# A quarter of each V row of the first two token blocks is added by GpSimd instead of VectorE

## The diff under test

GpSimd adds the last four of the sixteen column tiles of a V row (512 of 2048 columns) to `x2`, in two operations: the V row's part times the weight, in place, and then the sum. It does so three steps behind the gathers that it begins. VectorE's `add_row` takes the other twelve tiles. A V buffer is free when both have read it (`v_used` and the new `v_part`). GpSimd's part of the 256 steps is written out, where a loop stood. A semaphore of GpSimd's own is renamed and also orders its product before its sum.

```diff
@@ -79,6 +79,8 @@
 US, VS = 2, 4
 SLOTS = 4
 LAG = 2
+
+VT = 3 * KT // 4
 
 
 TURN_AT = (0, 11, 22, 33, 43, 52, 61, 70, 78)
@@ -337,13 +339,12 @@
-        const_step = sem("const_step")
+        pool_step = sem("pool_step")
...
@@ -423,6 +424,7 @@
         v_ready = [sem(f"v_ready{s}") for s in range(VS)]
         u_used = sem("u_used")
         v_used = sem("v_used")
+        v_part = sem("v_part")
         act_done = sem("act_done")
         w_ready = sem("w_ready")
         diag1_ready = sem("diag1_ready")
@@ -577,7 +579,43 @@
                             pool.indirect_dma_start(out=v_rows[s], out_offset=None, in_=v_tab[0], in_offset=at)\
                                 .then_inc(v_sems[s], 16)
 
-            gathers(PH, idx_ready, idx_cur, u_row, u_ready, u_used, 0, v_row, v_ready, v_used, 0)
+            def add_part(U, b, k):
+
+                s = k % VS
+                pool.wait_ge(w_ready, U * TOP + (k + 1))
+                pool.wait_ge(v_ready[s], U * (16 * TOP // VS) + 16 * (k // VS + 1))
+                pool.wait_ge(v_part, U * TOP + (k + VS))
+                dst = x2[:, VT:KT, b * P:b * P + P]
+                part = by_tile(v_row[s])[:, VT:KT, :]
+                G.tensor_scalar(part, part, act_w[:, k:k + 1], None, ALU.mult).then_inc(pool_step, 1)
+                pool.wait_ge(pool_step, 4 + U * TOP + (k + 1))
+                G.tensor_tensor(dst, part, dst, ALU.add).then_inc(v_part, 1)
+
+            def issue(U, k):
+
+                at = bass.IndirectOffsetOnAxis(ap=idx_cur[:, U % 2, k:k + 1], axis=0)
+                s = k % US
+                hold(pool, u_used, U * TOP + (k + 1), pool_passed)
+                pool.indirect_dma_start(out=u_row[s], out_offset=None, in_=u_tab[0], in_offset=at)\
+                    .then_inc(u_ready[s], 16)
+                s = k % VS
+                pool.wait_ge(v_part, U * TOP + (k + 1))
+                hold(pool, v_used, U * TOP + (k + 1), pool_passed)
+                pool.indirect_dma_start(out=v_row[s], out_offset=None, in_=v_tab[0], in_offset=at)\
+                    .then_inc(v_ready[s], 16)
+
+            for U in range(2 * PH):
+                hold(pool, idx_ready, U + 1, pool_passed)
+                for k in range(TOP):
+                    s = U * TOP + k
+                    issue(U, k)
+                    if s >= VS - 1:
+                        s -= VS - 1
+                        add_part(s // TOP, s // P, s % TOP)
+            for k in range(TOP - VS + 1, TOP):
+                add_part(2 * PH - 1, 1, k)
+            pool.wait_ge(v_part, STEPS + VS)
+
             gathers(PH // 2, idx_ready, idx_cur, u3_row, u2_ready, u2_used, 0, v_row, v_ready, v_used, STEPS, 2 * PH)
             gathers(PH // 2, idx2_ready, idx_cur2, u2_row, u2_ready, u2_used, PH * TOP, v2_row, v2_ready, v2_used, 0)
 
@@ -966,6 +1004,7 @@
             dve.sem_inc(out2["free"], 4)
             dve.sem_inc(u_used, US)
             dve.sem_inc(v_used, VS)
+            dve.sem_inc(v_part, VS)
             dve.sem_inc(mix_free, 2)
 
 
@@ -1302,7 +1341,8 @@
                 dve.wait_ge(v_ready[s], U * (16 * TOP // VS) + 16 * (k // VS + 1))
 
                 dve.wait_ge(v_used, U * TOP + (k + VS))
-                V.scalar_tensor_tensor(block_of(x2, b), by_tile(v_row[s]), act_w[:, k:k + 1], block_of(x2, b),
+                dst = x2[:, 0:VT, b * P:b * P + P]
+                V.scalar_tensor_tensor(dst, by_tile(v_row[s])[:, 0:VT, :], act_w[:, k:k + 1], dst,
                                        ALU.mult, ALU.add).then_inc(v_used, 1)
 
             def glu1_take(j):
@@ -1493,6 +1533,7 @@
             dve.wait_ge(u_used, STEPS + US)
             dve.sem_inc(u2_used, US)
             dve.wait_ge(v_used, STEPS + VS)
+            dve.wait_ge(v_part, STEPS + VS)
             dve.sem_inc(mix1_free, 1)
             with dve.Fori(2 * PH, 3 * PH - 1) as U:
                 chain.enter()
```

More of the change, by code:

```diff
@@ L345, in hybrid_block @@
         cols_done = sem("cols_done")
-        small_in = sem("small_in")
         gkw_in = sem("gkw_in")
@@ L544, in _ @@
             G = nc.gpsimd
-            G.memset(ident[:], 0.0).then_inc(const_step, 1)
-            pool.wait_ge(const_step, 1)
+            G.memset(ident[:], 0.0).then_inc(pool_step, 1)
+            pool.wait_ge(pool_step, 1)
             G.affine_select(out=ident[:], in_=ident[:], compare_op=ALU.not_equal, fill=1.0, base=0,
@@ L550, in _ @@
             G.memset(wgk[:, :, RANK:32], 0.0).then_inc(wgk_gap, 1)
-            G.memset(causal, 1.0).then_inc(const_step, 1)
-            pool.wait_ge(const_step, 2)
+            G.memset(causal, 1.0).then_inc(pool_step, 1)
+            pool.wait_ge(pool_step, 2)
             G.affine_select(out=causal, in_=causal, compare_op=ALU.is_ge, fill=0.0, base=0,
                             pattern=[[1, P]], channel_multiplier=-1).then_inc(consts, 1)
-            G.memset(reset, 1.0).then_inc(const_step, 1)
-            pool.wait_ge(const_step, 3)
+            G.memset(reset, 1.0).then_inc(pool_step, 1)
+            pool.wait_ge(pool_step, 3)
             G.memset(reset.rearrange("p (c t) -> p c t", t=P)[:, :, 0:1], 0.0).then_inc(consts, 1)
-            G.iota(iota_i[:], pattern=[[1, TOP]], base=0, channel_multiplier=0).then_inc(const_step, 1)
-            pool.wait_ge(const_step, 4)
+            G.iota(iota_i[:], pattern=[[1, TOP]], base=0, channel_multiplier=0).then_inc(pool_step, 1)
+            pool.wait_ge(pool_step, 4)
             G.tensor_copy(iota16[:], iota_i[:]).then_inc(consts, 1)
```

## The computation

```python
idx = jnp.take_along_axis(cand_i, best_pos, axis=-1)
gate = jax.nn.softmax(best_s, axis=-1)
u = jnp.take(u_tab, idx, axis=0)
act = jax.nn.gelu(jnp.einsum('thkd,td->thk', u, hb).astype(jnp.float32), approximate=False)
w = (gate * act).astype(hb.dtype)
return jnp.einsum('thk,thkd->td', w, jnp.take(v_tab, idx, axis=0))
```

## The kernel as it stood

| | |
|---|---|
| median of three runs | 4579.15 us (4574.87 to 4579.34) |
| profiled execution | 4576.65 us, span 4573.9 us |
| TensorE (PE) busy | 3703.6 us, 81% |
| VectorE (DVE) busy | 2743.7 us, 60% |
| ScalarE (ACT) busy | 873.1 us, 19% |
| GpSimd (POOL) busy | 1411.1 us, 31% |
| DMA | 1530.75 MB, mean 335 GB/s |

### Its profile

One profiled execution on the slowest core, in us unless ns is written; L12 is line 12 of the kernel. 1 busy time (PEld: TensorE's weight loads), 2 busy tenths in 40 slices (PEclk: granted clock), 3 DMA queues, 4 the chain that ended last, 5 costly groups with the idle time before them and its releaser, 6 DMA issues. The chain is left out here.

```text
span 4573.9 us, 45320 instructions
## 1 busy us (share of the span) xinstructions
PE 3703.6 (81%) x15280; PEld 2382.4 (52%) x15280; DVE 2743.7 (60%) x3996; ACT 873.1 (19%) x2034; POOL 1411.1 (31%) x1038
## 2 busy tenths in 40 slices
PE   6999999999999999676699897510688887677776
PEld 3444459997755677563588784310344443232332
DVE  1322149200599999865766677888676674445444
ACT  1322130100112111242111121111122222212111
POOL 0000000000022322333434444555545454344443
PEclk9999999999999999898799998765899999999999
DMA  3111127788699999999999999998999999999998
GB/s 115 47 64 64 46 84 290 261 301 292 214 365 375 368 414 417 397 406 424 412 406 425 408 425 413 387 359 321 409 412 423 422 397 412 380 414 422 418 418 361
DMA packets 220379, 1530.75 MB, mean 335 GB/s; under 512 B 27607, under 2 KB 33879, under 8 KB 34137
## 3 DMA queue, kind: packets, MB, share of 16 engines
q0 software_dynamic: 147456, 1073.81, 57.7%
q1 hardware_dynamic: 71088, 444.89, 25.3%
q10 hardware_dynamic: 1740, 10.91, 0.6%
HBM read 1525.32 MB, written 4.19 MB: 334 GB/s over the span
## 5 line engine op out<-in xcount | busy, mean ns | idle before, releaser
L1627 PE MATMUL bank<-arena_h,wring 128*128 128x128 f32 (+4 forms) x7808 | 1521.8, 358 | 64.3 <-DVE arena_h L1351 20.8
L1627 PEld LDWEIGHTS bank<-arena_h,wring 128*128 128x128 f32 x7808 | 1154.5, 194 | 427.1 <-issue 153.5
L573 POOL DMA_INDIRECT arena_c<-in_peer_u,arena_c x320 | 499.5, 1561 | 2368.7 <-issue 1272.5
L577 POOL DMA_INDIRECT arena_c<-in_peer_v,arena_c x512 | 673.4, 1315 | 645.6 <-PE bank L1916 173.7
L1295 DVE SCALAR_TENSOR_TENSOR arena_c<-arena_c 128x2048 f32<-128x2048 f32 x256 | 585.6, 2287 | 348.1 <-DMA arena_c<-in_peer_u,arena_c 347.9
L1951 PE MATMUL bank<-arena_c 128*128 128x512 f32 x1024 | 488.4, 626 | 173.9 <-ACT arena_c L921 163.3
L1305 DVE SCALAR_TENSOR_TENSOR arena_o<-arena_c,arena_o 128x2048 f32<-128x2048 f32 x256 | 600.5, 2346 | 3.4 <-ACT arena_c L758 0.9
L1916 PE MATMUL bank<-arena_c 128*128 128x512 f32 x1024 | 484.1, 621 | 121.5 <-ACT arena_c L879 121.4
L1531 DVE SCALAR_TENSOR_TENSOR arena_h<-arena_h,arena_c 128x2048 f32<-128x2048 f32 x128 | 292.6, 2291 | 298.8 <-DMA arena_h<-in_peer_u,arena_c 297.5
L756 ACT ACTIVATE arena_c<-arena_c 128x1 f32<-128x1 f32 x384 | 77.8, 203 | 2031.5 <-DVE arena_c L1295 1552.1
L1951 PEld LDWEIGHTS bank<-arena_c 128*128 128x128 f32 x1024 | 194.8, 198 | 467.5 <-ACT arena_c L921 245.9
(11 more groups left out here) (210 smaller groups left out, 2555.8 us busy)
## 6 DMA issues: line engine op xcount, KB each, us to landing
wring<-in_w_in SPq DMA_DIRECT2D x208, 1024.0 KB
wring<-in_gla_w_o SPq DMA_DIRECT2D x48, 1024.0 KB
wring<-in_conv_w_pw SPq DMA_DIRECT2D x48, 1024.0 KB
wring<-in_w_out SPq DMA_DIRECT2D x48, 1024.0 KB
wring<-in_peer_w_q SPq DMA_DIRECT2D x48, 1024.0 KB
wring<-in_w_v SPq DMA_DIRECT2D x16, 1024.0 KB
arena_c<-in_peer_v,arena_c POOLq DMA_INDIRECT x512, 14.3
arena_c<-in_peer_u,arena_c POOLq DMA_INDIRECT x320
```

What stands on the lines that cost most here:

```text
L573: pool.indirect_dma_start(out=u_rows[s], out_offset=None, in_=u_tab[0], in_offset=at)\
L577: pool.indirect_dma_start(out=v_rows[s], out_offset=None, in_=v_tab[0], in_offset=at)\
L1627: last = M(ps[bank][:, at:at + hi - lo], w_tile(slot)[:, k, :], act_in[:, k, lo:hi], start=k == 0, stop=k == KT - 1)
```

## Timing with the edit

New time over old: 1.0432, so slower.

The changed kernel takes 4776.75 us (median; 4771.69 to 4780.66), the kernel before 4578.01 us beside it: slower by 4.3%, ratio 1.0432 [1.0415, 1.0448]. The prediction was 4644 us, range 4545 to 4715. The direction was right, the size was not: 199 us instead of 65.

The account below looks back on a forecast made before the run. The prediction took VectorE to bound the kernel beside the convolution (first 78 steps) and the DMA engines from there on. Kernel before 4579 + 60 beside the convolution + 5 for later steps = 4644 us, range 4545 to 4715.

Parts of the forecast that it names:

- the early term: Beside the convolution, 78 steps: each costs VectorE 1.65 - 0.59 = 1.06 us, together 83 us, some 60 after idle time.
- GpSimd has room: Claim that GpSimd can take the two operations: busy 29 of 100 us beside the convolution, later 110 of 200.
- +5 us for the later steps: Around 3050 us: gathers wait behind GpSimd's adding, 0 to 20 us, say 5.
- The 5.9 us: Length of a step around 3050 us, taken as 100 / 17; VectorE's 84% are 4.9, and 1.06 more just fills it.
- The other side: Engines do not exclude each other; VectorE 0.59 us shorter in 45 to 78 steps, 26 to 46 us saved; faster 0.23.

## Looking back

### Why the prediction missed the size

**The main cause.** GpSimd's two operations read SBUF, and so does VectorE, with two operands, in nearly all that it does beside the convolution; the engines hold each other up. While VectorE sets the pace (steps 0 to 77, beside the convolution) this makes its own operations longer: with the change in these steps alone the kernel took 4640.6 us, 62 us more than before. In the later steps the operations, and what GpSimd waits for VectorE, make GpSimd's round as long as the step: with the change from step 78 on alone it took 4701.6 us, 123 us more. With memsets in place of the operations, as long as these take beside an idle VectorE but without reading, VectorE's tap and dot product had their old lengths (607 and 2289 ns) and the kernel took 4606 us instead of 4777. In the trace of the changed kernel, taps beside GpSimd's sum took 1.0 us longer, while VectorE's operations with one operand in PSUM kept their length there.

**Right in kind: VectorE bounds the early steps, and the engines hold each other up.** The forecast was about +60 us beside the convolution. Measured: +66 us by step 80 in the changed kernel. With the change there alone VectorE's busy time grew by 57.2 us (adding V rows -37.8, convolution taps +76.2, dot products +18.8), and step 80 came 57.2 us later. The Trainium skill, "SBUF — State Buffer", section "SBUF: two separate sides", says that a VectorE operation with two SBUF inputs and a GpSimd operation that reads SBUF exclude each other for the whole instruction, and that a GpSimd operation that only writes does not. The memsets agree with the second part (528 ns each, VectorE's dot product and tap unchanged). With the first part the trace agrees only in part. On GpSimd's side it agrees: a product begun beside a dot product took 2.79 us instead of 1.58, and counted back from its end it got going when the dot product ended. But VectorE is held up for about 1.0 us of the 1.26 us that the sum takes alone, and for 0.43 us of the product's 1.58. With the change in steps 0 to 77 alone it lost (76.2 + 18.8 + 3.7) / 78 = 1.27 us a step on the mean, the 3.7 being what adding took beyond 1813 ns a row, its length with the operations left out; GpSimd's two operations take 2.84 us alone.

**Right by luck: the size of the early term.** It was put together as 1.65 us of GpSimd work, all of it lost to VectorE, less 0.59 us saved, 83 us over 78 steps, of which idle time was to take up about 23. In fact the operations take 1.58 + 1.26 = 2.84 us even where VectorE is idle; 1.27 us of that falls on VectorE, and the saving is 2346 - 1813 = 533 ns, not 587, since a quarter fewer columns is not quite a quarter less time. Net 57.2 / 78 = 0.73 us a step, with no idle time to take it up. The sum came out because two misjudgements offset each other.

**Wrong: "GpSimd has room", and so +5 us for the later steps.** This is the step that failed. The prediction saw that gathers would wait behind GpSimd's adding, but priced it at 0 to 20 us; the changed kernel lost 115.8 us between steps 80 and 255. Three things were missing.

- The operations were sized from a memset of the same shape (526 ns) at 0.75 and 0.9 us; they take 1.58 and 1.26 alone, and 2.28 and 1.67 on the mean of the changed kernel, where they wait for VectorE.
- A busy share of 110 of 200 us was read as room. GpSimd does one thing after the other: the gather for U, the gather for V, the product, the sum. What the change adds delays the next U gather, and the next dot product waits for that row. From step 220 to 250 a step took (3379.8 - 3146.9) / 30 = 7.8 us; before, it took (3198.6 - 3006.3) / 30 = 6.4 us. GpSimd was busy for 7.2 of the 7.8: starting the U gather 2.27, starting the V gather 1.43, product 1.96, sum 1.53.
- It was costed on VectorE (4.9 us of a 5.9 us step, plus 1.06). But in the changed kernel VectorE was idle there for 31%; the engine to add up was GpSimd. The 5.9 us were misread, too: they are 100 us over 17 operations, two of which lie only in part in that stretch; 36.81 us of 2.346 us each are 15.7, so a step of 6.4 us. At 84% and 1.06 us more that would just fill the step as well, so the term does not change by it.

One round of GpSimd in the changed kernel, from one U gather to the next:

```profile
3221.31 2.95 POOL L599 DMA_INDIRECT arena_c<-in_peer_u,arena_c  x1 [0.15 <-POOL arena_o L592]
3224.56 1.35 POOL L604 DMA_INDIRECT arena_c<-in_peer_v,arena_c  x1 [0.30 <-issue]
3225.95 1.58 POOL L590 TENSOR_SCALAR arena_c<-arena_c 128x512 f32<-128x512 f32 x1
3227.62 1.26 POOL L592 TENSOR_TENSOR arena_o<-arena_c,arena_o 128x512 f32<-128x512 f32 x1
3229.03 3.12 POOL L599 DMA_INDIRECT arena_c<-in_peer_u,arena_c  x1 [0.15 <-POOL arena_o L592]
```

What GpSimd waited for between steps 220 and 250 (us in total, times, longest), first in the kernel before, then in the changed one:

```profile
POOL arena_c L573 <- DVE arena_c L1295: 76.9, 20, 5.5
...
POOL arena_c L604 <- issue: 9.1, 30, 0.3
POOL arena_c L599 <- POOL arena_o L592: 4.8, 31, 0.2
```

Before, it waited 76.9 us for the dot product to free a U buffer; in the changed kernel it never did, and its own round is the step.

That the length of the round is enough shows with seven memsets in place of the operations, 4.04 us a step where these took 3.91, but without reading: VectorE's dot product and adding were no longer than with the operations left out, and still 92 us, against 116, were lost between steps 80 and 255. With five memsets, 2.87 us a step and so about the operations' own time, it was 29 us: the round may grow by almost 3 us a step for little, and the next microsecond costs a great deal. In the changed kernel that microsecond is what the two operations wait for VectorE: alone they take 2.92 us with the hop between.

**The other side was overrated too.** If the engines did not exclude each other, the change was to bring 26 to 46 us, up to step 80. With the operations left out altogether it was 10 us, and 18 us in all (4560.9 us): VectorE's saved time went into waiting for TensorE (21.4 us, where there was none) and for U rows (20.3 us instead of 6.1). VectorE at 99.8 of 100 us did bind, but TensorE (100 of 100) and the DMA engines (a share of 0.97) were close to binding as well.

**Open.** In the stretch behind the 256 steps the changed kernel loses 16 us more, and 9 us even without the operations; there GpSimd waits for the last part before it starts the next gathers. With the change in steps 0 to 77 alone, where no part is left to wait for, it is 2 us. The wait was not tested by itself.

### What to carry to other kernels

Before work goes to an engine that starts the transfers, write down its whole round per step, with the lengths that operations have beside the other engine, and compare it with the step: a busy share of 55% left room for less than 3 us in a step of 6.4 us. Moving elementwise work with SBUF operands from VectorE to GpSimd was a loss here, where VectorE is full of operations with two SBUF operands; a quarter of an operation moved saved 0.53 us and cost 1.27. And first ask what the change would bring if it were free: here that was 18 us.

### What the runs showed of the hardware

Starting a gather on GpSimd is held up as well, in the kernel before already. Its timeline:

```profile
3081.69 2.35 DVE L1305 SCALAR_TENSOR_TENSOR arena_o<-arena_c,arena_o 128x2048 f32<-128x2048 f32 x1
...
3082.58 2.27 POOL L573 DMA_INDIRECT arena_c<-in_peer_u,arena_c  x1 [2.95 <-DVE arena_c L1295]
3084.78 2.29 DVE L1295 SCALAR_TENSOR_TENSOR arena_c<-arena_c 128x2048 f32<-128x2048 f32 x1 [0.74 <-DMA arena_c<-in_peer_u,arena_c]
3085.15 2.73 POOL L577 DMA_INDIRECT arena_c<-in_peer_v,arena_c  x1 [0.30 <-issue]
...
3086.99 2.35 DVE L1305 SCALAR_TENSOR_TENSOR arena_o<-arena_c,arena_o 128x2048 f32<-128x2048 f32 x1
...
3088.18 1.97 POOL L573 DMA_INDIRECT arena_c<-in_peer_u,arena_c  x1 [0.30 <-issue]
3090.45 0.93 POOL L577 DMA_INDIRECT arena_c<-in_peer_v,arena_c  x1 [0.30 <-issue]
```

The last one, with VectorE idle, takes 0.93 us. The three others end at 3084.85, 3087.88 and 3090.15 us, each 0.81 us behind the end of the VectorE operation that was running (3084.04, 3087.07, 3089.34). This sign that GpSimd waits for VectorE stood in the trace of the kernel before.

GpSimd's product by a factor for each partition, with one tensor read, takes 1.58 us for 128x512 in float32; its sum of two tensors takes 1.26 us, and a memset 0.53. The Trainium skill, "GPSIMD Engine Reference", section "Performance versus the Vector engine", gives 4497 ns for a sum of 2048 float32 columns; a quarter of that, an estimate, is 1.12 us, near the 1.26 measured.

Whether GpSimd's operations hold up one of VectorE depends on what that one reads. The trace of the changed kernel:

```profile
2719.01 2.31 POOL L592 TENSOR_TENSOR arena_o<-arena_c,arena_o 128x512 f32<-128x512 f32 x1
...
2720.12 0.68 DVE L1416 TENSOR_TENSOR arena_c<-bank,arena_c 128x512 f32<-128x512 f32 x1
...
2720.83 1.03 DVE L1417 TENSOR_TENSOR arena_h<-arena_c,arena_h 128x512 f32<-128x512 f32 x1
```

The first operation of VectorE has one operand in a PSUM bank (TensorE's result buffer) and lies wholly beside the sum; it takes 0.68 us, as in the kernel before (0.69). The next has both in SBUF and begins in the last half microsecond of the sum; it takes 1.03 us instead of 0.69. All 58 taps that ran beside the last 1.25 us of a sum took 1.00 to 1.02 us longer; six operations with an operand in PSUM and 25 searches for maxima and their places, which read one tensor, took at most 0.02 us longer. Two operands from SBUF are not the only case that is held up: with the change in steps 0 to 77 alone, a copy of 128x16 took 1.23 us beside a sum instead of 0.16.

With the change in steps 0 to 77 alone, 76 of the 78 sums made one operation of VectorE longer by 0.95 to 1.08 us, and 57 of the 78 products one by 0.34 to 0.48 us. So VectorE loses less than the 2.84 us that the two operations take alone, mainly because the product lets it go on after 0.43 of its 1.58 us. GpSimd's two operations wait (3.09 - 1.58) + (1.74 - 1.26) = 1.99 us a step for VectorE in these steps. Why the product holds VectorE up for so short a part of its time the runs do not show.
